# Pairwise sums for a convolution's norm, and three other moves between engines, in a two-layer hybrid transformer step

**Profiler page.** One profiled execution on the slowest core, in us unless ns is written; L12 is line 12 of the kernel. 1 busy time (PEld: TensorE's weight loads), 2 busy tenths in 40 slices (PEclk: granted clock), 3 DMA queues, 4 the chain that ended last, 5 costly groups with the idle time before them and its releaser, 6 DMA issues.

```text
span 2296.1 us, 36571 instructions
## 1 busy us (share of the span) xinstructions
PE 2240.2 (98%) x13582; PEld 1840.9 (80%) x13582; DVE 1447.7 (63%) x2477; ACT 1116.0 (49%) x1824; POOL 85.2 (4%) x164
## 2 busy tenths in 40 slices
PE   6899999999999999999999999999999999999998
PEld 3677777778877887887887777887788888888887
DVE  2378756756655665665567875666566666666665
ACT  2244564744444444444456445665454445544444
POOL 0000000000000000000000000000000000000000
PEclk7899999999999999999999999999999999999999
DMA  9998779797689579669856887567856656556653
GB/s 358 401 358 314 280 263 318 273 323 253 192 305 312 185 246 321 230 191 324 283 196 232 306 294 270 185 188 267 280 182 196 192 186 194 184 183 191 194 186 108
DMA packets 402936, 570.70 MB, mean 249 GB/s; under 512 B 10180, under 2 KB 365048, under 8 KB 382072
## 3 DMA queue, kind: packets, MB, share of 16 engines
q1 hardware_dynamic: 377464, 399.07, 53.4%
q0 software_dynamic: 23040, 167.78, 18.9%
q10 hardware_dynamic: 2304, 2.10, 0.3%
HBM read 565.76 MB, written 3.15 MB: 248 GB/s over the span
## 4 chain that ended last, share of the span: by engine, by line
PE 88%; DMA 3%; ACT 3%; DVE 2%; SPq 2%; issue 1%; ACTq 0%; DVEq 0%; POOLq 0%
PE bank L608 44%; PE bank L611 22%; PE bank L702 7%; PE bank L499 6%; PE bank L705 4%; DMA ada<-in_w_ada 3%; SPq L402 1%; ACT hi L868 1%; PE bank L535 1%; ACT xg L947 1%; DMA raw<-in_w_in 1%; PE bank L644 1%; DVE lo L1167 0%; PE bank L538 0%; PE bank L825 0%
## 5 line engine op out<-in xcount | busy, mean ns | idle before, releaser
L1167 DVE TENSOR_TENSOR lo<-raw,hi 128x1024 fp32r<-128x1024 f32 x688 | 825.2, 1223 | 454.1 <-ACT hi L868 452.8
L868 ACT ACTIVATE hi<-raw 128x1024 fp32r<-128x1024 f32 x688 | 709.9, 1054 | 483.2 <-PE bank L611 310.5
L608 PE MATMUL bank<-act,hi 128*128 128x512 f32 x2304 | 724.8, 396 | 1.2 <-DVE tsum L1372 1.2
L608 PE MATMUL bank<-hs,hi 128*128 128x512 f32 x2048 | 651.0, 399 | 3.9 <-DVE hs L1228 3.9
L611 PEld LDWEIGHTS bank<-act,lo 128*128 128x128 f32 x2304 | 432.8, 188 | 102.4
L611 PEld LDWEIGHTS bank<-hs,lo 128*128 128x128 f32 x2048 | 386.4, 189 | 92.1
L611 PE MATMUL bank<-act,lo 128*128 128x256 f32 x2304 | 452.7, 278 | 0.0
L611 PE MATMUL bank<-hs,lo 128*128 128x256 f32 x2048 | 403.9, 279 | 0.0
L608 PEld LDWEIGHTS bank<-act,hi 128*128 128x128 f32 x2304 | 350.7, 189 | 5.6 <-issue 3.4
L608 PEld LDWEIGHTS bank<-hs,hi 128*128 128x128 f32 x2048 | 313.0, 189 | 38.0 <-issue 37.8
L953 ACT ACTIVATE tmp<-bank 128x256 f32<-128x256 f32 x328 | 108.2, 381 | 378.2 <-PE bank L611 312.6
(11 more groups left out here) (166 smaller groups left out, 1283.9 us busy)
## 6 DMA issues: line engine op xcount, KB each, us to landing
raw<-in_w_mlp SPq DMA_DIRECT2D x256, 1024.0 KB, 5.8
ada<-in_w_ada POOLq DMA_DIRECT2D x160, 1024.0 KB, 7.5
raw<-in_w_in SPq DMA_DIRECT2D x48, 1024.0 KB, 5.0
raw<-in_w_out SPq DMA_DIRECT2D x32, 1024.0 KB, 5.4
pre_a<-in_w_ada SPq DMA_DIRECT2D x32, 512.0 KB, 8.6
pre_q<-in_w_ada SPq DMA_DIRECT2D x16, 512.0 KB, 10.7
ada<-in_w_ada SPq DMA_DIRECT2D x16, 512.0 KB, 10.7
raw<-in_w_in SPq DMA_DIRECT2D x16, 512.0 KB, 10.0
```

The lines of the kernel that those rows point to most:

```text
L608: pe.matmul(pb[2 * g + j][:, :], hi[:, h, k, j * P:(j + 1) * P], acts[:, k_, :], start=(k_ == 0), stop=False)
L868: act.activation(hi[:, o % 4, :, :], raw[:, s, 4 * sub:4 * sub + 4, :], ACT.Copy).then_inc(hi_ready, 1)
L1167: dve.tensor_tensor(lo[:, o % 4, :, :], raw[:, s, 4 * sub:4 * sub + 4, :], hi[:, o % 4, :, :].bitcast(f32), ALU.subtract).then_inc(lo_read ...
```

**Old kernel.**

- median of three runs: 2301.3 us
- profiled execution, and its span: 2297.81 us, 2296.1 us
- TensorE busy (matmul; weight load): 2240.2 us, 98%; 1840.9 us, 80%
- VectorE busy: 1447.7 us, 63%
- ScalarE busy: 1116.0 us, 49%
- DMA moved: 570.70 MB, mean 249 GB/s
- chain that ended last, by engine: TensorE 88%, DMA 3%, ScalarE 3%, VectorE 2%, SyncE's queue 2%

**Computes.**

```python
def layer_norm(x, g, b):                       # over the 512 channels of the convolution
    mu = jnp.mean(xf, axis=-1, keepdims=True)
    var = jnp.mean(jnp.square(xf - mu), axis=-1, keepdims=True)
    return (xf - mu) * lax.rsqrt(var + NORM_EPS) * g + b
def conv_module(u, w, b, ln_g, ln_b):
    a, gt = jnp.split(u, 2, axis=-1)
    h = a * jax.nn.sigmoid(gt)
    y = depthwise_conv(h, w)                   # 31 taps
    return jax.nn.silu(layer_norm(y + b, ln_g, ln_b))
def apply_rope(x, cos, sin):
    x1, x2, x3, x4 = jnp.split(x, 4, axis=-1)
    rot = jnp.concatenate([-x2, x1, -x4, x3], axis=-1)
    return x * cos + rot * sin
def trunk_layer(x, mod, lp, ...):              # mod: a projection of the conditioning by w_ada
    h = rms_norm(x, g_attn) * (1 + scale1) + shift1
    u_conv, q_g, k_g, v_g, q_w, k_w, v_w = split(h @ w_in)
    mix = concat(conv_module(u_conv), global_attention, window_attention) @ w_out
    x = x + gate1 * mix
    h2 = rms_norm(x, g_mlp) * (1 + scale2) + shift2
    return x + gate2 * (square(relu(h2 @ w_mlp1)) @ w_mlp2)
```

**Patch.** Four things are changed together. (1) The norm of the convolution: VectorE adds channel tiles 0, 1 to 2, 3, and TensorE sums two tiles over the partitions instead of four, for the mean and for the variance. (2) The exchange of 32-row groups for the rotary turn, a matmul with a permutation matrix before, is four ScalarE copies of 32 partitions each, into `rot` in SBUF, which VectorE then reads. (3) The opening: the small vectors and the sinks are loaded through GpSimd's queue instead of SyncE's, four units are multiplied before the vectors are turned instead of none, the convolution's columns are loaded by one DMA of 1 MB instead of two of 512 KB and in another order of columns, and ScalarE copies the gate's values out of PSUM. (4) The scalings of residual tiles 12 to 15 are done between the tiles of the norm.

```diff
 # (1) TensorE, VectorE
-                        pe.wait_ge(conv_tap, TAP_OPS * (l + 1))
+                        pe.wait_ge(conv_folded, 2 * l + 1)
...
-                        column_sums(pb[5][:, 0:TOK], [yconv[:, ch, :] for ch in range(CT)]).then_inc(conv_pe, 1)
+                        column_sums(pb[5][:, 0:TOK], [ysq[:, ch, :] for ch in range(2)]).then_inc(conv_pe, 1)
...
+                    if step == 46:
+                        dve.wait_ge(conv_tap, TAP_OPS * (l + 1))
+                        dve.wait_ge(kq_summed, 3 * (l + 1))
+                        dve.tensor_tensor(ysq[:, 0:2, :], yconv[:, 0:2, :], yconv[:, 2:4, :], ALU.add)\
+                           .then_inc(conv_folded, 1)
+                    if step == 50:
+                        dve.wait_ge(conv_act, 5 * l + 2)
+                        dve.tensor_tensor(ysq[:, 0:2, :], ysq[:, 0:2, :], ysq[:, 2:4, :], ALU.add).then_inc(conv_folded, 1)
 # (2) TensorE -> ScalarE
-                def exchange(l, r, z):
-                    after(pe, rope_done, 8 * l + r)
...
-                    pe.matmul(pb[5][:, 0:TOK], perm, zq[:, z:z + 2, P:TOK], start=True, stop=True)\
-                      .then_inc(swap_ready, 1)
+                def exchange(r, z, l=l):
+                    after(act, rope_done, 8 * l + r - 1)
+                    for to in range(0, P, 32):
+                        of = to ^ 32
+                        ins = act.activation(rot[to:to + 32, r % 2, :].rearrange("p (h q) -> p h q", h=2),
+                                             zq[of:of + 32, z:z + 2, P:TOK], ACT.Copy)
+                    ins.then_inc(swap_ready, 1)
...
-                    own.done(dve.tensor_tensor(rt, pb[5][:, 0:TOK].rearrange("p (h q) -> p h q", h=2),
-                                               rows2(sinT), ALU.mult))
+                    own.done(dve.tensor_tensor(rt, rt, rows2(sinT), ALU.mult))
 # (3) SyncE -> GpSimd, TensorE, ScalarE
-                    sp.dma_start(vrows[r:r + src.shape[0], l, b, :], src).then_inc(vecs_in, 16)
+                    pool.dma_start(vrows[r:r + rows_of.shape[0], l, b, :], rows_of).then_inc(vecs_in, 16)
...
-                    for g in range(2):
-                        sp.dma_start(raw[:, j % 4, 4 * g:4 * g + 4, :], w_conv[:, j // 2, g, :, j % 2, :])\
-                          .then_inc(raw_landed[j % 4], 16)
+                    sp.dma_start(raw[:, j % 4, :, :].rearrange("p (k g) n -> p k (g n)", g=2), w_conv[:, j // 2, :, j % 2, :])\
+                      .then_inc(raw_landed[j % 4], 16)
...
+            for u in range(4):
+                quarter_unit(u)
             pe.wait_ge(vecs_in, 16 * 10 * DEPTH)
...
-            for u in range(8):
+            for u in range(4, 8):
                 quarter_unit(u)
...
-                        if l == 0 and step in (16, 20):
-                            pe.wait_ge(conv_gated, g + 1)
+                        if l == 0 and step == 16:
+                            pe.wait_ge(conv_copied, 2)
+                        elif l == 0 and step == 20:
+                            pe.wait_ge(gate_sig, 2)
...
+            def open_values(g):
+                act.wait_ge(half_used, 13 + g)
+                act.activation(zc[:, 2 * g:2 * g + 2, :], pb[g][:, :].rearrange("p (c q) -> p c q", c=2),
+                               ACT.Copy).then_inc(conv_copied, 1)
 # (4) ScalarE
-                                for k in {3: (0, 1), 4: (2, 3), 5: (4, 5), 6: (6, 7), 7: (8, 9), 8: (10, 11), 9: (12,), 10: (13,)}[o]:
+                                for k in range(2 * (o - 3), min(2 * (o - 2), 12)):
                                     scaled(kind, l, c, k)
...
-                    for k in (14, 15):
-                        scaled(*(("out", l, -1) if shift == SHIFT2 else ("down", l - 1, CHUNKS - 1)), k)
                     act.wait_ge(mods_done, vectors_done(l, shift))
-                    norm_tiles(q, shift, l, range(KT))
+                    for k in range(0, KT, 2):
+                        norm_tiles(q, shift, l, (k, k + 1))
+                        if k < 8:
+                            scaled(*(("out", l, -1) if shift == SHIFT2 else ("down", l - 1, CHUNKS - 1)), 12 + k // 2)
```

More of the change, by code:

```diff
@@ L235, in build @@
     vecs_turned, vecs_ready = sem("vecs_turned"), sem("vecs_ready")
-    x_turned, x_ready, x_summed, conv_gated = sem("x_turned"), sem("x_ready"), sem("x_summed"), sem("conv_gated")
+    x_turned, x_ready, x_summed, conv_gated, conv_copied = sem("x_turned"), sem("x_ready"), sem("x_summed"), sem("conv_gated"), sem("conv_copied")
     cache_landed = [sem("cached_keys_landed"), sem("cached_values_landed")]
@@ L240, in build @@
     conv_act, conv_dve, conv_pe = sem("conv_act"), sem("conv_dve"), sem("conv_pe")
+    conv_folded = sem("conv_folded")
     swap_ready, rope_done = sem("swap_ready"), sem("rope_done")
@@ L306, in chunk_place, with raw_chunk @@
         return o // 2 % 4, o % 2
+    def raw_chunk(n, o, slot, sub):
+        if isinstance(n, int) and 8 * n + o < OPEN_STEPS:
+            return raw[:, slot, :, :].rearrange("p (k g) n -> p k g n", g=2)[:, :, sub, :]
+        return raw[:, slot, 4 * sub:4 * sub + 4, :]
     def quarter(kind, i, a):
@@ L378, in _ @@
                 sp.dma_start(xtok[:, s, :], t[name].rearrange("a q d -> (a q) d")).then_inc(x_in, 16)
[L379 to L393, removed]
-                    sp.dma_start(vrows[r:r + src.shape[0], l, b, :], src).then_inc(vecs_in, 16)
-            w_conv = t["w_in"][0][:, 0:2 * CONV].rearrange("(q k p) (g c n) -> p q g k c n", q=QUARTERS, k=4, g=2, c=2)
+            w_conv = t["w_in"][0][:, 0:2 * CONV].rearrange("(q k p) (c n) -> p q k c n", q=QUARTERS, k=4, c=2)
             w_pre = t["w_ada"][0].rearrange("(p k) (m n) -> p k m n", k=KT, m=VECTORS)
@@ L456, in vector @@
                     pool.dma_start(ada[:, k % 2, :], src[:, k, bass.ds(m_src * D, D)]).then_inc(ada_landed[k % 2], 16)
+            for l in range(DEPTH):
+                for b, r, rows_of in (
+                    (0, V_BADA, t["b_ada"][l].rearrange("(r p) -> r p", p=P)),
+                    (0, V_GATTN, t["g_attn"][l].rearrange("(r p) -> r p", p=P)),
+                    (0, V_GMLP, t["g_mlp"][l].rearrange("(r p) -> r p", p=P)),
+                    (1, V_TAP, t["conv_w"][l].rearrange("k (r p) -> (k r) p", p=P)),
+                    (1, V_CONVB, t["conv_b"][l].rearrange("(r p) -> r p", p=P)),
+                    (2, V_LNG, t["conv_ln_g"][l].rearrange("(r p) -> r p", p=P)),
+                    (2, V_LNB, t["conv_ln_b"][l].rearrange("(r p) -> r p", p=P)),
+                    (2, V_QN, t["q_norm_g"][l:l + 1]),
+                    (2, V_KN, t["k_norm_g"][l:l + 1]),
+                    (2, V_GF, t["g_final"].rearrange("(r p) -> r p", p=P)),
+                ):
+                    pool.dma_start(vrows[r:r + rows_of.shape[0], l, b, :], rows_of).then_inc(vecs_in, 16)
+            pool.dma_start(sinks[:, :, :].rearrange("p l h -> p (l h)"),
+                         t["sink"].rearrange("l h -> (l h)").partition_broadcast(P)).then_inc(sinks_in, 16)
             for m in range(PRE_JOBS // 4, VECTORS):
@@ L732, in mix_ops @@
                         sums(2 * KV, [qsq[:, 2, :], qsq[:, 3, :]])
[L733 to L737, removed]
                     if step == VECTOR_STEP[l] + 1:
@@ L743, in mix_ops @@
                         sums(2 * KV + 4, [qsq[:, c, :] for c in range(4)])
-                        pe.wait_ge(q_scaled, 3 * l + 3)
-                        exchange(l, 3, QG + 4)
                     if step == 36:
@@ L748, in mix_ops @@
                         turn4([zq[:, VG + v, s * P:(s + 1) * P] for s in range(S) for v in range(KV)])
-                    if step == 41:
-                        pe.wait_ge(bank_freed, n4 + 20)
-                        exchange(l, 4, KW)
                     if step == 43:
@@ L754, in mix_ops @@
                         turn4([zq[:, z, 0:P] for z in (KG, KG + 1, KW, KW + 1)])
[L755 to L760, removed]
                     if step == 47:
-                        pe.wait_ge(conv_tap, TAP_OPS * (l + 1))
+                        pe.wait_ge(conv_folded, 2 * l + 1)
                         pe.wait_ge(act2_ready, l * ACT2_LAYER + 4)
-                        column_sums(pb[5][:, 0:TOK], [yconv[:, ch, :] for ch in range(CT)]).then_inc(conv_pe, 1)
+                        column_sums(pb[5][:, 0:TOK], [ysq[:, ch, :] for ch in range(2)]).then_inc(conv_pe, 1)
                     if step == 51:
-                        pe.wait_ge(conv_act, 5 * l + 2)
+                        pe.wait_ge(conv_folded, 2 * l + 2)
                         pe.wait_ge(act2_ready, l * ACT2_LAYER + 6)
-                        column_sums(pb[5][:, 0:TOK], [ysq[:, ch, :] for ch in range(CT)]).then_inc(conv_pe, 1)
+                        column_sums(pb[5][:, 0:TOK], [ysq[:, ch, :] for ch in range(2)]).then_inc(conv_pe, 1)
                     if step == 56:
@@ L795, in sums @@
                     mm.then_inc(kq_summed, 1)
-                def exchange(l, r, z):
```

(55 more changed lines are left out.)

**Effect.** About level: a run takes 0.28% less time than it did.

The changed kernel takes 2294.51 us (median of 20 runs, 2291.91 to 2301.46), the kernel before 2301.56 us (median of 20, 2297.68 to 2307.0). The ratio is 0.9972, with a 95% interval of 0.9966 to 0.9978: 0.28% faster, 6.4 us. The profiled execution took 2293.41 us with a span of 2291.8 us.

The account below looks back on a forecast made before the run. The prediction took TensorE to bound the mixer stages and loads the opening. It summed 11 us off TensorE, 3 us opening and 1 us scalings to 15 us, 2301.3 - 15 = 2286 us, range 2277 to 2297 us.

Parts of the forecast that it names:

- I expect the copies to fit: Mixer stages: 64 ScalarE copies of 32 partitions cost nothing, as ScalarE waits 48.3 us for TensorE before its first-stage splits.
- TensorE sets the pace: Mixer stage, 200 to 240 us: TensorE busy 38.96 of 40 us, VectorE 30.56, ScalarE 21.12.
- The size of what leaves TensorE: Mixer stages: exchanges 10.5 us and half the norm's column sums 3.8 us leave TensorE; 11 of 14.3 us counted for overlap.
- what leaves TensorE shortens the run by its own length: Mixer stages: whatever leaves TensorE's stream should shorten the run by about its own length.
- The opening, 3 us: Opening: weights asked for earlier fill the DMA hole from 8 to 16 us, worth 3.3 us, counted as 3 us.
- The scalings at the norms, 1 us: Three norm boundaries: the reordered scalings were put at 1 us.
- The strongest way to the other side: Sixteen exchanges waiting on ScalarE cost TensorE 1.5 us each, vector loads come 5 us late: 2315 us; slower given 0.06.

**Why the gain was under half of the forecast.**

The forecast was 15 us faster, 2286 us; measured were 6.4 us, 2294.5 us. The direction was right and the time lies in the stated range (2277 to 2297 us), but the gain is less than half of what was forecast.

**The main cause.** The ScalarE copies of one exchange, the last of each layer in step 52, made TensorE wait for ScalarE. Of the 9.5 us that left TensorE's list up to step 51 of the two mixer stages (3.5 us of column sums and 6.0 us for fourteen exchanges), 7.2 us came back in steps 52 to 56. These steps took 22.2 us per layer before and 25.8 and 25.9 us after. In step 52 ScalarE has a list of its own that TensorE needs the end of: two copies of partial sums, a split, the root of the convolution's norm between two table loads of 1.28 us each, and the exponentials. It ended 0.5 us before TensorE needed it. The change put four copies of an exchange (1.70 us) into this list and took 1.3 us off TensorE's path beside it (two matmuls of the second column sum, 0.86 us, and the exchange, 0.43 us). TensorE then idled 2.58 us, and behind the wait its clock ran at the lower level, 1.2 GHz, for 3.4 us. With only this last exchange of each layer put back on TensorE, the other seven left on ScalarE, the kernel took 2289.0 us, a ratio of 0.9951 (0.9937 to 0.9964) instead of 0.9972, and the five steps took 23.07 us. With the root left out, and so without the two table loads, the time was 2289.7 us and the five steps took 22.10 us. Moving the last exchange behind the exponentials did not help: 2293.2 us, with the waits moved to steps 54 and 56.

**The failed step: "I expect the copies to fit".** This put the cost of the copies on ScalarE at nothing. It rested on a sum: ScalarE waited 48.3 us for TensorE before its splits in one mixer stage, and the copies need 13.3 us per layer (26.6 us in two). The sum was true; the wait even remained at 35.8 us. But slack is a matter of place. Fourteen of the sixteen exchanges stand where ScalarE has time, and their 0.43 us each were a full gain: the steps from 25 to 48 without the sum of step 47 fell from 98.4 to 94.5 us in the second layer, 0.8 us of which is a longer step 38 in the kernel before. With all sixteen exchanges put back on TensorE the kernel took 2295.8 us (0.998, 0.9971 to 0.9989), with only the last of each layer put back 2289.0 us: the fourteen are worth 6.7 us by the ratios. The other two stand at the one place where ScalarE was within 0.5 us of being the limit. The stretch from which the prediction read that TensorE sets the pace, 200 to 240 us, lies ahead of step 52 (295.5 to 301.0 us in the kernel before). ScalarE's timeline for that step, which the page before did not show but the trace did, would have told this.

**The size of what leaves TensorE, counted as 11 us of 14.3 us busy:** nearly right. The steps of the column sums became 1.73 us shorter per layer, 3.5 us in all, and an exchange is worth 0.43 us, 6.9 us for sixteen: 10.4 us. The records overlap, so their 14.3 us of busy time overstate what is freed. That what leaves TensorE shortens the run by its own length held for the fourteen exchanges and the first sum, and not for the second sum and the last exchange.

**The opening, 3 us:** right in kind, and about right in size. With the opening changed alone the kernel was 3.9 us faster (0.9983, 0.9974 to 0.9992, so 1.8 to 6.0 us). The hole in the DMA's work from 8 to 16 us was filled, from 186 and 289 to 397 and 383 GB/s, though 16 to 20 us fell from 406 to 301 GB/s. Over these 12 us that makes 0.8 MB more, or 2.0 us at 406 GB/s, and not the 3.3 us that the prediction worked out without the new hole. The lead also differs between executions: in the seven profiled ones with this opening the mixers begin at 133.1 to 136.3 us, in that of the kernel before at 137.4 us. They begin earliest (133.1 to 133.5 us) where the granted clock stayed at 1.00 from 100 us to the mixers, and latest (136.3 us) where it was 0.50 for 6.8 us from 116 us on. The kernel before had 3.4 us at 0.50 from 120 us on, so part of the 4.3 us between its trace and the changed kernel's goes with the clock. What sets this was not tried, nor were the parts of the opening's change taken one by one.

**The scalings at the norms, 1 us:** not seen, and not run alone. TensorE's waits at the norms are 3.9 us for the split tiles before and after, and 2.9 and 2.6 us for the squares.

**The strongest way to the other side** (2315 us: an exchange waits on ScalarE for VectorE and holds up the next split, and the vector loads come late) looked at ScalarE's order, and rightly, but at the wrong wait. Ahead of the copies ScalarE idled 1.6 us in the whole run; the vector loads came in time. The harm was in the copies' own length ahead of something that TensorE needed.

**The sum with measured terms:** opening -3.9, column sums -3.5, fourteen exchanges 14 x 0.43 = -6.0, steps 52 to 56 +7.2 (the 0.43 us of each of the last two is in it): -6.2 us, beside a measured -6.4 us. That these come so near is partly luck: the opening's term is uncertain by 2 us either way, and the spans of the two profiled executions differ by 4.3 us (2296.1 and 2291.8 us). The first layer's steps 30 and 32, 2.0 us longer in the changed kernel's trace, are left out of the sum: TensorE waited there for units of the modulation weights. The total of such waits between 160 and 345 us was 0.7 us in the kernel before and 1.1 to 5.0 us in the kernels with the changed opening; whether the earlier start of the mixers causes them was not tried.

**The column sums themselves.** The name of the change is about them, and they are a small part of it. With four tiles put back and the rest kept the kernel took 2295.6 us (0.9976, 0.9967 to 0.9985), about 1 us more, with overlapping intervals. In the steps themselves the shorter sums gained nothing there: steps 47, 51 and 52 to 56 took 32.8 us per layer with four tiles and 32.9 and 33.0 us with two. With all exchanges on TensorE they do gain: these steps took 31.05 us with four tiles (the kernel before) and 30.2 us with two. These 0.9 us are the gain of the first sum. That of the second, 0.86 us, is returned within five steps (23.08 us instead of 22.23), since ScalarE's list starts when TensorE ends the weight matmuls of step 51, ahead of the sum, and doesn't become shorter.

**What to carry to other kernels.**

Before moving work to an engine "with slack", read that engine's timeline at each place where the work will stand, up to the result that the bottleneck needs next; the sum of its waits over a stage says nothing of the place. Where two lists run side by side between the same two events, compare their lengths: shortening one by a microsecond and lengthening the other by one moves the difference by two (here by 1.3 + 1.7 us, against a slack of 0.5 us). A move made of many equal pieces can be split: here fourteen pieces gained 6 us and two lost most of it.

**What the runs showed of the hardware.**

A ScalarE copy of 32 partitions took as long as an operation on 128 with the same columns, so four copies that make up one tile cost four times one. Groups of the changed kernel (the first row has two forms, both with 256 columns on 128 partitions, 418 and 416 ns):

```profile
L953 ACT ACTIVATE thid<-xT 128x256 f32 (+1 forms) x160 | 66.8, 418 | 157.4 <-DVE xT L1355 153.4 <-issue 4.0
...
L1093 ACT ACTIVATE rot<-zq 32x256 f32<-32x256 f32 x64 | 26.6, 415 | 1.6 <-DVE zq L1412 0.7
```

The Trainium skill, page "ScalarE: Activation LUTs", section "What ACT_TABLE_LOAD costs", puts an activation with immediate operands on 128 partitions at 186 ns plus 0.833 ns per column, which gives an estimate of 399 ns for 256 columns. The trace has 415 ns for the copies of 32 partitions.

Taking the exponential and the root in turn cost two table loads in step 52, 1.28 us each, and replacing the root by a copy with a bias removed both. The same page of the Trainium skill, section "Table sets: the hidden batching unit", says that functions of different sets each need a load and that simple copies are in every set; the trace agrees. The Trainium skill, the same page, section "What ACT_TABLE_LOAD costs", gives 1.28 us for the load and about 1.38 us of drain, 2.66 us for every switch. Here the load began at 290.71 us, 0.01 us after the copies ended, and the root began at 292.01 us, 0.02 us after the load, so on this path a switch cost 1.31 us. With both loads gone the time from the end of the copies to the end of the exponentials fell from 4.19 to 1.49 us, 1.35 us for each load. The measurement decides.

Behind the idle 2.58 us the granted clock was 0.50 for 3.4 us, in both layers; with a wait of 1.7 us in the same step (four tiles in the sums) it stayed at 1.00 there. A stall of a tuned TensorE stage thus cost more than its own length: step 53, with no wait in it, took 3.69 and 4.43 us instead of 2.87.
